# A four-layer encoder on eight cores: taps and diagonals of the last convolution move to ScalarE and GpSimd

## The chip, the cores and the metric

One Trainium2 chip; the kernel runs as one launch on 8 of its cores. The metric is the device time in microseconds (us) of the slowest core. Cores 0 to 3 are one die, cores 4 to 7 the other. The engines of a core are TensorE (PE in the profile; PEld is its weight load), VectorE (DVE), ScalarE (ACT), GpSimd (POOL) and SyncE (SP), which issues the transfers.

## The reference

Two groups of tokens (256 and 512) go through four layers with shared weights; the mixers of the layers are convolution, RWKV, neighbourhood attention, convolution. Each layer also attends to 256 memory tokens. What the change touches is the convolution, 31 taps on each of 1024 channels, and the normalized input of layer 2:

```python
def mixer_conv(h, conv_w, conv_b, ln_g, ln_b):
    z = h[..., :W_TOK] * jax.nn.sigmoid(h[..., W_TOK:])
    z = lax.conv_general_dilated(z, conv_w[:, None, :], (1,), [(CONV_WIDTH // 2, CONV_WIDTH // 2)],
                                 dimension_numbers=('NWC', 'WIO', 'NWC'), feature_group_count=W_TOK) + conv_b
    return jax.nn.silu(layer_norm(z, ln_g, ln_b))

for l in range(DEPTH):
    hn = rms_norm(x, pre_norm[l])
    h = hn @ w_in                      # mixer columns | memory queries | gate columns
    ...
    br = jnp.concatenate([tok, mo], -1) * jax.nn.silu(gate)
    x = x + rms_norm(br @ w_out, post_norm[l])
```

## The kernel before

Channels lie on the 128 partitions in eight blocks, tokens in the free dimension. Layers 0 and 1 hold up to 512 tokens on each core; in layer 2 keys and values are made for all of them, but queries, and all of layer 3, only for the core's own 104 tokens and 15 more at each side (134 columns, `loc_x` and `loc_n`), which VectorE picks out of `xT` and `xn` with masks. A block of the convolution is two projection tiles on TensorE, taken out of PSUM by ScalarE, then VectorE's product into `z_pad`, and the 31 taps of it: in the last layer VectorE has 15, four are products on ScalarE (`z_tap`, a ring of three) that GpSimd adds up in `z_pool`, and twelve are matmuls on TensorE with a diagonal matrix (`diag`, two buffers), which ScalarE forms from the identity and the tap's weights. VectorE adds the three parts, and the mean over all channels follows when the eight blocks are done. In layer 0 TensorE has no taps. Weights come through a ring of four tiles that SyncE fills in order.

Of the kernel before, what the change touches and what calls it, by code (L numbers as in the profile page):

```python
# [18 lines left out]
ACT = mybir.ActivationFunctionType  # L19
ALU = mybir.AluOpType  # L20
# [12 lines left out]
TAPS = 31  # L33
HALO = TAPS // 2

CONV_TAPS = ((19, 12, 0), (15, 4, 12))
PE_TAPS = max(t[2] for t in CONV_TAPS)
QUARTERS = 4
TAP_RING = 3
# [6 lines left out]
WINDOWS = max(GROUP_CORES)  # L46
# [18 lines left out]
APAR = TAPS + 3  # L65
# [114 lines left out]
def trunk_kernel(nc, x, mem, w_mem, w_a, w_b, w_c, w_out, gains, a_par, b_par, lora_up, bias,  # L180
# [5 lines left out]
    with ctx:  # L186
        def sem(name):
            return ctx.enter_context(nc.semaphore(name))

        def sb(name, *shape, stack=ctx, dtype=F32):  # L190
            return stack.enter_context(nc.sbuf_tensor(name, [P, *shape], dtype))

        ps = ctx.enter_context(nc.psum_tensor("ps", [P, 8, 512], F32))
        xn = sb("xn", KD, N)
# [6 lines left out]
        ident, ones, bones = square[:, 0, :], square[:, 1, :], square[:, 2, :]  # L201
# [3 lines left out]
        xT = sb("xT", KD, N, stack=region)  # L205
# [4 lines left out]
        loc_x = sb("loc_x", KD, L, stack=region)  # L210
        loc_n = sb("loc_n", KD, L, stack=region)
# [23 lines left out]
        diag = sb("diag", 2, PE_TAPS, P, stack=conv)  # L235
        apar = sb("apar", 8 * APAR, stack=conv)
# [53 lines left out]
        sq_ready, sq_used, guarded, log_taken, root, kept_rows, scaled, normed, picked = (sem(n) for n in  # L290
            ("sq_ready", "sq_used", "guarded", "log_taken", "root", "kept_rows", "scaled", "normed", "picked"))
# [5 lines left out]
        glu_done, conv_done, diag_done, conv_ps = (sem(n) for n in ("glu_done", "conv_done", "diag_done", "conv_ps"))  # L297
# [24 lines left out]

        taps_before = [8 * sum(t[1] for t in CONV_TAPS[:la]) for la in range(2)]
        adds_before = [8 * sum(t[1] - 1 for t in CONV_TAPS[:la]) for la in range(2)]
        conv_ps_before = [8 * sum(t[2] > 0 for t in CONV_TAPS[:la]) for la in range(2)]
        diag_before = [8 * sum(t[2] for t in CONV_TAPS[:la]) for la in range(2)]

# [6 lines left out]
        def in_norm(l):  # L334
            return 2 * l + 1 if l else 0
# [29 lines left out]
        def x_of(l):  # L365

            return (xT, xn) if WIDTH[l] == N else (loc_x, loc_n)
# [98 lines left out]
        def _(pe):  # L466
# [20 lines left out]
            def project(*tile):  # L487
                for _ in project_steps(*tile):
                    pass
# [22 lines left out]
            def values(l, i):  # L512
                for _ in value_steps(l, i):
                    pass
# [138 lines left out]
            for l in range(LAYERS):  # L653
                kind, w, rows = KINDS[l], WIDTH[l], ROWS[l]
                src = x_of(l)[1]
                if kind == 2:

                    for p in range(2):
                        project(l, "pairs", p, 1, xn, N, None if p else (normed, in_norm(l)))
                        values(l, p)  # L660
                    pe.wait_ge(picked, 2 * (WINDOWS + 1))
                if l:
                    for i in range(4):
                        project(l, "q", i, 0, src, w, None if i or kind == 2 else (normed, in_norm(l)))
                if kind == 0:
                    la = l // 3

                    def taps(i):
                        pe_taps = CONV_TAPS[la][2]
                        if not pe_taps:  # L670
                            return

                        pe.wait_ge(glu_done, 9 * la + i + 2)
                        pe.wait_ge(diag_done, diag_before[la] + (i + 1) * pe_taps)
                        if i >= 2:

                            pe.wait_ge(conv_done, 8 * la + i - 1)
                        for n in range(pe_taps):
                            at = TAPS - pe_taps + n
                            ins = mm(ps[:, conv_bank(i), 0:w], diag[:, i % 2, n, :], z_pad[:, i % 2, at:at + w],  # L680
                                     start=n == 0, stop=n == pe_taps - 1)
                        ins.then_inc(conv_ps, 1)
# [393 lines left out]
        def _(act):  # L1076
            a_ = Serial(act)
            f = nc.scalar.activation
# [85 lines left out]
            for l in range(LAYERS):  # L1164
# [22 lines left out]
                if kind == 0:  # L1187
                    la = l // 3
                    first_tap, count, pe_taps = CONV_TAPS[la]
                    act.wait_ge(apar_in, 16 * (la + 1))  # L1190

                    def tap_products(i, which):


                        act.wait_ge(glu_done, 9 * la + i + 2)
                        for n in which:
                            at, c = taps_before[la] + i * count + n, first_tap + n
                            old = i * count + n - TAP_RING
                            if old >= 0:

                                act.wait_ge(tap_added, adds_before[la] + old // count * (count - 1) + max(old % count, 1))
                            a_.go(tap_ready, f(z_tap[:, at % TAP_RING, 0:w], z_pad[:, i % 2, c:c + w], ACT.Copy,  # L1202
                                               scale=apar[:, i * APAR + c:i * APAR + c + 1]))

                    for i in range(8):

                        if i >= 2 and pe_taps:

                            act.wait_ge(conv_ps, conv_ps_before[la] + i - 1)
                        for n in range(pe_taps):  # L1210
                            c = i * APAR + TAPS - pe_taps + n
                            a_.go(diag_done, f(diag[:, i % 2, n, :], ident, ACT.Copy, scale=apar[:, c:c + 1]))

                        act.wait_ge(glu_done, 9 * la + max(i, 1))
                        take(l, "pairs", i, 0, z_in[:, i % 2, 0:w], ACT.Copy)
                        if l:
                            if i:
                                tap_products(i - 1, range(count // 2))
                            take(l, "pairs", i, 1, z_gate[:, i % 2, 0:w], ACT.Sigmoid)
                            if i:  # L1220
                                tap_products(i - 1, range(count // 2, count))
                        else:
                            one, two, _ = TAP_PARTS
                            if i:
                                tap_products(i - 1, range(one))
                            take(l, "pairs", i, 1, z_gate[:, i % 2, 0:w], ACT.Sigmoid)
                            if i:
                                tap_products(i - 1, range(one, one + two))
                            for name, m in BETWEEN[i]:
                                if name == "mem":  # L1230
                                    take_memory(0, m)()
                                else:
                                    take_q(m)
                            if i:
                                tap_products(i - 1, range(one + two, count))
# [277 lines left out]
        def _(pool):  # L1513
            g_ = Serial(pool)
# [13 lines left out]
            for l in range(LAYERS):  # L1528
                w = WIDTH[l]
                if KINDS[l] == 0:  # L1530
                    la = l // 3
                    pool.wait_ge(apar_in, 16 * (la + 1))
                    _, count, _ = CONV_TAPS[la]
                    for i in range(8):

                        to = z_pool[:, i % 2, 0:w]
                        if i >= 2:

                            pool.wait_ge(conv_done, 8 * la + i - 1)
                        for n in range(1, count):  # L1540
                            at = taps_before[la] + i * count + n
                            pool.wait_ge(tap_ready, at + 1)
                            new = z_tap[:, at % TAP_RING, 0:w]
                            old = z_tap[:, (at - 1) % TAP_RING, 0:w] if n == 1 else to
                            g_.do(tap_added, nc.gpsimd.tensor_tensor(to, old, new, ALU.add))  # L1545
# [88 lines left out]
                if WIDTH[l] == N and l not in PART_LAYERS:  # L1634
                    for i in range(PLAIN_OUT, 8):
                        n = num[l, "out", i, 0]
# [7 lines left out]
        def _(dve):  # L1644
# [50 lines left out]

            def pick_window():

                for src, dst in ((xT, loc_x), (xn, loc_n)):
                    v_.do(picked, ve.memset(dst[:, :, :], 0.0))
                    for c in range(WINDOWS):  # L1700
                        at = c * LOCAL_OUT - HALO
                        a, b = max(at, 0), min(at + L, N)
                        part = dst[:, :, a - at:b - at]
                        v_.do(picked, stt(part, src[:, :, a:b], pick_c[:, c:c + 1], part, ALU.mult, ALU.add))
# [6 lines left out]
            for l in range(LAYERS):  # L1711
                kind, w, rows = KINDS[l], WIDTH[l], ROWS[l]
                x_now, out_now = x_of(l)
                if kind == 0:
                    la = l // 3
                    dve.wait_ge(apar_in, 16 * (la + 1))
                    own, count, pe_taps = CONV_TAPS[la]
# [13 lines left out]
                    for i in range(8):  # L1731
# [13 lines left out]
                        dst, even, odd = z_out[:, i, 0:w], ps[:, TAP_BANK, 0:w], ps[:, TAP_BANK + 1, 0:w]  # L1745
# [34 lines left out]
                if kind == 0:  # L1780
# [8 lines left out]
                    for k in range(KD):  # L1789
                        dve.wait_ge(l_silu, 8 * la + k + 1)  # L1790
                        dst = br[:, k, 0:w]
# [406 lines left out]
```

## Time and profile before

| what | value |
|---|---|
| time, median of 3 runs | 1710.41 us (1696.81 to 1833.15) |
| the profiled execution: its time, its span | 1710.85 us, 1709.3 us (core 4) |
| spans of the 8 cores | 1689.7 to 1709.3 us |
| busy share of the span: PE, DVE, ACT, POOL | 93%, 48%, 40%, 29% |
| share of TensorE in the chain that ended last | 82% |
| convolution of the last layer, core 4, stretch 1576 to 1626 us: busy PE, DVE, ACT, POOL | 48.07, 40.97, 39.76, 9.90 us |
| granted TensorE clock in that stretch | 1.00 of full speed |

How to read it: the span runs from the first to the last instruction of the slowest core. The busy time of an engine is summed over its instructions; neighbouring instructions overlap a little, so that a mean duration can be longer than the distance from one to the next. The chain of waits is followed back from the last instruction: at each step to what released it.

### The profile page before, as it was taken

How to read it: one execution, taken by the hardware profiler on the slowest of the kernel's cores; microseconds unless marked ns; L12 is line 12 of the kernel's file. 1: busy time of each engine (PE TensorE's matmuls, PEld its weight loads, DVE VectorE, ACT ScalarE, POOL GpSimd, SP SyncE). 2: the span in 40 equal slices, each digit the busy share in tenths (PEclk: the TensorE clock that was granted, in tenths of full speed). 3: DMA queues.
4: the chain of work that ended last, by engine and by line, in shares of the span. 5: the costliest groups of instructions: out<-in, count | busy, mean ns of one | idle time of the engine just before them, and what ended most of it. 6: DMA issues, size and time to landing. Idle time of an engine off the chain costs nothing.

```text
span 1709.3 us, 44019 instructions; the slowest of 8 cores (1689.7 to 1709.3 us)
## 1 busy us (share of the span) xinstructions
PE 1595.8 (93%) x16710; PEld 1072.9 (63%) x16710; DVE 826.0 (48%) x1593; ACT 689.6 (40%) x1554; POOL 499.2 (29%) x456
## 2 busy tenths in 40 slices
PE   7999899999997999999999999999999889988976
PEld 3444336675443577677777777776456756777956
DVE  2887432403214566676667677753134143333822
ACT  3445454322433344444444445433221432224852
POOL 1576800520013434444444444321011011210200
PEclk9999988789998999999999999999999899998987
DMA  5222111215131001010101010000152533334532
GB/s 160 90 74 87 55 44 64 96 38 168 42 97 40 29 16 43 3 43 3 43 3 43 3 55 16 3 28 27 50 191 62 169 99 91 101 99 143 171 96 88
DMA packets 34531, 118.41 MB, mean 69 GB/s; under 512 B 5051, under 2 KB 8763, under 8 KB 33278
## 3 DMA queue, kind: packets, MB, share of 16 engines
q1 hardware_dynamic: 34326, 115.60, 21.8%
q8 instruction: 138, 2.26, 0.5%
q14 instruction: 67, 0.55, 0.1%
HBM read 111.49 MB, written 4.10 MB: 68 GB/s over the span
## 4 chain that ended last, share of the span: by engine, by line
PE 82%; ACT 6%; DVE 6%; issue 4%; POOL 1%; DMA 1%; ACTq 0%; DVEq 0%; SPq 0%; POOLq 0%
PE ps L481 33%; PE ps L831 20%; PE ps L556 4%; PE ps L540 3%; PE ps L584 3%; PE ps L863 3%; PE ps L505 2%; PE ps L646 2%; PE ps L602 2%; PE ps L680 1%; PE ps L528 1%; PE ps L635 1%; PE ps L800 1%; PE ps L573 1%; PE ps L805 1%
## 5 line engine op out<-in xcount | busy, mean ns | idle before, releaser
L481 PE MATMUL ps<-xn,ring 128*128 128x512 f32 x1168 | 553.4, 615 | 7.0 <-ACT br L1084 6.2
L481 PEld LDWEIGHTS ps<-xn,ring 128*128 128x128 f32 x1168 | 217.3, 194 | 260.6 <-issue 256.1
L1614 POOL TENSOR_TENSOR lev<-ab,level 128x256 f32<-128x256 f32 x192 | 151.2, 788 | 197.9 <-PE ps L831 116.9
L1943 DVE TENSOR_TENSOR inv_t<-inv_t,ps 128x256 f32<-128x256 f32 x160 | 64.3, 404 | 145.6 <-PE ps L831 143.4
L1545 POOL TENSOR_TENSOR z_pool<-z_pool,z_tap 128x512 f32<-128x512 f32 (+1 forms) x96 | 111.0, 1156 | 29.0 <-POOL z_pool L1545 16.1
L481 PE MATMUL ps<-loc_n,ring 128*128 128x134 f32 x768 | 108.7, 300 | 6.7 <-DMA ring<-in_w_c 3.9
L831 PEld LDWEIGHTS ps<-inv,lev 64*64 64x64 f32 x2560 | 80.9, 135 | 49.3 <-issue 49.3
L1753 DVE SCALAR_TENSOR_TENSOR ps<-z_pad,apar,ps 128x512 f32<-128x512 f32 (+1 forms) x224 | 111.3, 580 | 0.2 <-issue 0.2
L481 PEld LDWEIGHTS ps<-loc_n,ring 128*128 128x128 f32 x768 | 101.9, 208 | 13.4 <-issue 12.8
L1364 ACT ACTIVATE prod<-ps 128x256 f32<-128x256 f32 x160 | 59.3, 382 | 102.5 <-PE ps L831 96.2
L1557 POOL TENSOR_TENSOR na_bm<-na_bias,na_mask 67x2048 f32<-67x2048 f32 x8 | 36.1, 4517 | 208.1 <-DVE exps L1689 148.0
L831 PE MATMUL ps<-inv_t,prod 64*64 64x64 f32 x2560 | 90.2, 219 | 4.9 <-ACT prod L1364 4.0
L831 PEld LDWEIGHTS ps<-inv_t,prod 64*64 64x64 f32 x2560 | 82.1, 135 | 17.1 <-issue 16.7
L831 PE MATMUL ps<-inv,lev 64*64 64x64 f32 x2560 | 91.1, 220 | 0.0
L1525 POOL TENSOR_SCALAR memn<-memr,gain 128x256 f32<-128x256 f32 x32 | 33.4, 1062 | 191.3 <-PE ps L602 89.7
L1202 ACT ACTIVATE z_tap<-z_pad,apar 128x512 f32<-128x512 f32 (+1 forms) x128 | 76.1, 637 | 29.4 <-POOL z_pool L1545 22.6
L1676 DVE TENSOR_REDUCE stat<-ps 128x2 f32<-128x512 f32 (+1 forms) x24 | 16.2, 688 | 131.7 <-PE ps L738 131.7
L556 PE MATMUL ps<-br,ring 128*128 128x512 f32 (+1 forms) x256 | 79.6, 460 | 0.0
L584 PE MATMUL ps<-sq,square 128*128 128x512 f32 (+2 forms) x144 | 60.2, 533 | 18.7 <-ACT sq L1090 18.4
L1596 POOL TENSOR_TENSOR ar<-cum,sg 128x512 f32<-128x512 f32 x16 | 26.1, 1630 | 160.9 <-DVE cum L1833 91.4
L1370 ACT ACTIVATE rhs<-ps 128x64 f32<-128x64 f32 x128 | 28.4, 224 | 109.8 <-PE ps L831 109.4
L1674 DVE TENSOR_TENSOR scores<-ps,na_bm 67x1024 f32<-67x1024 f32 x16 | 19.5, 1220 | 100.3 <-PE ps L759 100.3
(211 smaller groups left out, 2895.7 us busy)
## 6 DMA issues: line engine op xcount, KB each, us to landing
ring<-in_w_a SPq DMA_DIRECT2D x56, 512.0 KB, 3.9
ring<-in_w_b SPq DMA_DIRECT2D x37, 512.0 KB, 4.2
ring<-in_w_c SPq DMA_DIRECT2D x36, 512.0 KB, 4.3
ring<-in_w_out SPq DMA_DIRECT2D x16, 640.0 KB, 4.0
ring<-in_w_out SPq DMA_DIRECT2D x20, 512.0 KB, 3.5
ring<-in_w_mem SPq DMA_DIRECT2D x16, 512.0 KB, 3.6
na_bias<-in_bias SPq DMA_DIRECT2D x8, 512.0 KB
xT<-in_x SPq DMA_DIRECT2D x4, 512.0 KB, 8.8
```

Source lines behind the costliest of these rows:

```text
L481: ins = mm(ps[:, n % 2, 0:w], ring[:, n % RING, k * P:(k + 1) * P], src[:, k, 0:w], start=k == 0, stop=k == KD - 1)
L540: ins = mm(dst, a[:, j % 2, k * P:(k + 1) * P], b[:, branch(k), 0:w], start=part == k == 0, stop=part == 2 and k == KB - 1)
L556: ins = mm(ps[:, n % 2, 0:w], ring[:, n % RING, k * P:(k + 1) * P], br[:, branch(k), 0:w], start=k == 0, stop=k == PART - 1)
L584: mm(ps[:, 6, 0:w], ones, sq[:, k % 2, 0:w], start=k == 0, stop=k == KD - 1).then_inc(sq_used, 1)
L831: ins = mm(out[r], lhs[r], rhs_[r], **kw)
L863: ins = mm(out[r, c * C:(c + 1) * C], tokens(rows, d, c)[r], ident[r, r], start=True, stop=True)
L1202: a_.go(tap_ready, f(z_tap[:, at % TAP_RING, 0:w], z_pad[:, i % 2, c:c + w], ACT.Copy, scale=apar[:, i * APAR + c:i * APAR + c + 1]))
L1364: a_.go(i_taken, f(prod[:, d, :, :].rearrange("p c t -> p (c t)"), ps[:, LEVEL_BANK[d], 0:QUAD * C], ACT.Copy))
L1545: g_.do(tap_added, nc.gpsimd.tensor_tensor(to, old, new, ALU.add))
L1614: g_.do(q_levels, nc.gpsimd.tensor_tensor(lev[:, d, v % 2, :, :], ab[:, g % 2, d, :, 0:C], level[:, d, v, :].unsqueeze(1).to_broadcast([P, ...
L1753: v_.go(conv_taps[c % 2], stt(new, at(c), tap(c), old, ALU.mult, ALU.add))
L1943: v_.go(i_x, ve.tensor_tensor(to, to, ps[:, LEVEL_BANK[d], QUAD * C:2 * QUAD * C], ALU.subtract))
```

## The change

In the last layer (second entry of `CONV_TAPS`: VectorE's taps, ScalarE's products, TensorE's taps) TensorE has eight taps a block instead of twelve, and ScalarE and GpSimd eight instead of four. The diagonals are formed on GpSimd by `tensor_scalar` instead of on ScalarE, one block ahead of its sums. VectorE picks the local columns of `xn` before those of `xT`, and TensorE's projections in layer 2 wait for the first of the two; GpSimd's bias sums still wait for both.

```diff
-CONV_TAPS = ((19, 12, 0), (15, 4, 12))
+CONV_TAPS = ((19, 12, 0), (15, 8, 8))
...
-                    pe.wait_ge(picked, 2 * (WINDOWS + 1))
+                    pe.wait_ge(picked, WINDOWS + 1)
...
                     for i in range(8):
-
-                        if i >= 2 and pe_taps:
-
-                            act.wait_ge(conv_ps, conv_ps_before[la] + i - 1)
-                        for n in range(pe_taps):
-                            c = i * APAR + TAPS - pe_taps + n
-                            a_.go(diag_done, f(diag[:, i % 2, n, :], ident, ACT.Copy, scale=apar[:, c:c + 1]))
...
-                    _, count, _ = CONV_TAPS[la]
+                    _, count, pe_taps = CONV_TAPS[la]
+
+                    def diagonals(i):
+                        if i >= 2 and pe_taps:
+
+                            pool.wait_ge(conv_ps, conv_ps_before[la] + i - 1)
+                        for n in range(pe_taps):
+                            c = i * APAR + TAPS - pe_taps + n
+                            g_.go(diag_done, nc.gpsimd.tensor_scalar(diag[:, i % 2, n, :], ident, apar[:, c:c + 1], None, ALU.mult))
+
+                    diagonals(0)
                     for i in range(8):
+                        if i < 7:
+                            diagonals(i + 1)
...
-                for src, dst in ((xT, loc_x), (xn, loc_n)):
+                for src, dst in ((xn, loc_n), (xT, loc_x)):
                     v_.do(picked, ve.memset(dst[:, :, :], 0.0))
```

## Rows read from the trace of the kernel before

**Rows 1.** Chain of waits, core 4, layers 2 and 3: start us, us, what.

```profile
1312.45 4.53 POOL na_bm L1557
1318.11 5.94 DMA ring<-in_w_c
...
1602.48 3.67 PE ps L481 x32
1606.15 2.74 PE ps L680 x24
```

**Rows 2.** Groups by line and shape, core 4, 1576 to 1626 us.

```profile
L1753 DVE SCALAR_TENSOR_TENSOR ps<-z_pad,apar,ps 128x134 f32<-128x134 f32 x94 | 25.8, 356 | 0.2 <-issue 0.2
...
L1545 POOL TENSOR_TENSOR z_pool<-z_pool,z_tap 128x134 f32<-128x134 f32 x14 | 6.6, 471 | 3.5 <-ACT z_tap L1202 2.1 <-POOL z_pool L1545 1.4
```

**Rows 3.** GpSimd's scalings by source line, core 4: duration ns min/median/max.

```profile
L1525 POOL TENSOR_SCALAR memn<-memr,gain x32: 919/924/1948, 30.7 to 1257.7; 128x256 f32<-128x256 f32 x32
L1602 POOL TENSOR_SCALAR kk<-xk,bpar x16: 1559/1562/2387, 518.2 to 1084.2; 128x512 f32<-128x512 f32 x16
```

## The prediction

> The change acts in the last layer's convolution, eight channel blocks of 134 columns. A block costs TensorE 3.67 us of projections and 2.74 us of taps, 6.41 us, and TensorE runs without a gap there [rows 1]. GpSimd only does three additions a block, 0.47 us each [rows 2].
>
> With eight taps instead of twelve TensorE has 1.83 us of taps, 5.50 us a block. ScalarE loses twelve diagonals and gains four products. GpSimd gets seven additions and eight diagonals a block. The additions depend on each other: 0.47 us and about 0.20 us of hand-over each, 4.8 us together. Its scaling of 256 columns takes 0.92 us, that of 512 columns 1.56 us [rows 3]; the line through both gives an estimate of 0.60 us for 128 columns, so 4.8 us for eight diagonals. GpSimd then needs 9.6 us a block against 6.41 us, and sets the pace of the stage.
>
> The diagonals of blocks 0 and 1 can be built beforehand, so on the path lie eight sets of additions and six of diagonals: 8 x 4.8 + 6 x 4.8 = 67 us. From 1579 us, where the first products can stand, that ends at about 1646 us, and the last block, whose products follow two gate tiles, at about 1648 us. The kernel before has its convolution done at 1634 us. The mean over channels waits for it, so nothing hides the 14 us; 1 us more for TensorE's clock after its pauses.
>
> Local tokens: the projections that use them start at 1324.3 us, held by a weight load that is issued after GpSimd's first bias sum; that sum still waits for both pickings, so this is worth 0 us [rows 1].
>
> The strongest way to the other side: GpSimd forms a diagonal in about 0.2 us, keeps pace at 6.4 us, and the four taps fewer at the end bring the kernel to 1708 us.
>
> I predict 1725 us, range 1711 to 1741 us; faster by over 2% 0.02, within 2% 0.90, slower by over 2% 0.08.

## The result and the profile after

The changed kernel took 1719.49 us (median of 6 runs, 1715.23 to 1758.29) against 1699.99 us of the kernel before (6 runs); the ratio is 1.0091 with a 95% interval of 1.0050 to 1.0133. That is 15.5 us more (0.0091 x 1699.99), a slowdown clear of the noise and under 2%. The profiled execution took 1715.23 us; its slowest core is core 5 with a span of 1713.7 us. In some runs the cores of one die were held at a lower clock, so the ratio is taken over the runs without this (the medians of all six runs are 19.5 us apart), and below whole spans are compared only between undisturbed cores, those whose mean granted clock was at least 0.957, and the rest goes by stretches inside the profiles.

| what | before | after |
|---|---|---|
| span of core 0 | 1694.0 us | 1706.6 us |
| its stretch from the normalized local input to the last sum of the convolution | 70.6 us | 89.3 us |
| its stretch from there to the end | 75.5 us | 73.8 us |
| from its first tap on TensorE to that sum: GpSimd busy | 11.30 of 53.5 us | 53.95 of 73.3 us |
| TensorE busy, granted clock | 52.12 us, 1.00 | 55.33 us, 0.86 |
| ScalarE busy | 39.34 us | 27.23 us |

The stretches are the differences of start times: of the last instruction that writes the normalized `loc_n` and of the last addition of the taps out of PSUM. In the view by source line of the changed kernel, core 0 (duration in ns min/median/max, then first and last start), the two are 1543.5 and 1632.8 us:

```profile
L1665 DVE SCALAR_TENSOR_TENSOR loc_n<-loc_x,gain,rstd x8: 344/386/462, 1541.2 to 1543.5; 128x134 f32<-128x134 f32 x8
...
L1733 DVE TENSOR_TENSOR z_out<-z_out,ps x8: 294/294/296, 1569.0 to 1632.8; 128x134 f32<-128x134 f32 x8
```

Before, they are 1547.9 and 1618.5 us on the same core:

```profile
L1660 DVE SCALAR_TENSOR_TENSOR loc_n<-loc_x,gain,rstd x8: 352/355/358, 1546.0 to 1547.9; 128x134 f32<-128x134 f32 x8
...
L1728 DVE TENSOR_TENSOR z_out<-z_out,ps x8: 295/296/296, 1574.6 to 1618.5; 128x134 f32<-128x134 f32 x8
```

The stretch is much the same on every core: 69.2 to 70.6 us before, 87.3 to 89.5 us after. Nothing ahead of it moved: the eight cores reach the first of the two marks between 1543.5 and 1551.5 us after, six of the eight between 1543.7 and 1551.6 us before.

What fills it is seen on GpSimd's timeline, core 0 (start, duration, engine, line, operation, count; in brackets the idle time ahead and what ended it):

```profile
1592.75 4.67 POOL L1534 TENSOR_SCALAR diag<-square,apar 128x128 f32<-128x128 f32 x8 [0.23 <-POOL z_pool L1550]
1597.38 0.47 POOL L1550 TENSOR_TENSOR z_pool<-z_tap 128x134 f32<-128x134 f32 x1
1598.05 0.47 POOL L1550 TENSOR_TENSOR z_pool<-z_pool,z_tap 128x134 f32<-128x134 f32 x1 [0.20 <-POOL z_pool L1550]
...
1601.42 0.47 POOL L1550 TENSOR_TENSOR z_pool<-z_pool,z_tap 128x134 f32<-128x134 f32 x1 [0.20 <-ACT z_tap L1202]
1602.13 4.67 POOL L1534 TENSOR_SCALAR diag<-square,apar 128x128 f32<-128x128 f32 x8 [0.23 <-POOL z_pool L1550]
```

One block is 1602.13 - 1592.75 = 9.38 us: eight diagonals in 4.67 us (0.58 us each, back to back) and seven additions 0.67 us apart. In this block GpSimd is never idle for more than 0.23 us, the hand-over from one addition to the next: it is the pace. TensorE's block before was 6.41 us [rows 1], with GpSimd at three additions [rows 2]. The groups of core 5, 1561 to 1670 us (busy us, mean ns, idle before and its releasers), show who waits:

```profile
L481 PE MATMUL ps<-loc_n,ring 128*128 128x134 f32 x362 | 50.8, 299 | 11.6 <-ACT z_gate L1084 11.6
...
L1534 POOL TENSOR_SCALAR diag<-square,apar 128x128 f32<-128x128 f32 x48 | 28.1, 605 | 1.7 <-POOL z_pool L1550 1.7
...
L1202 ACT ACTIVATE z_tap<-z_pad,apar 128x134 f32<-128x134 f32 x64 | 23.8, 404 | 37.4 <-POOL z_pool L1550 35.2 <-ACT z_gate L1084 1.0 <-ACT z_in L1084 0.7
...
L1748 DVE TENSOR_TENSOR z_pad<-z_in,z_gate 128x134 f32<-128x134 f32 x8 | 4.1, 515 | 29.7 <-ACT z_gate L1084 29.5 <-DVE z_out L1761 0.2
```

ScalarE waits 35.2 us for GpSimd's additions, because its ring of three products is full. VectorE waits 29.5 us and TensorE 11.6 us for the gate tile, which ScalarE takes between the products. So these two waits, which name ScalarE, go back to GpSimd as well.

The end of the stage, core 3, on TensorE's timeline:

```profile
1593.13 1.99 PE L680 MATMUL ps<-z_pad,diag 128*128 128x134 f32 x16
...
1612.47 3.04 PE L680 MATMUL ps<-z_pad,diag 128*128 128x134 f32 x16
1620.41 3.91 PE L680 MATMUL ps<-z_pad,diag 128*128 128x134 f32 x16 [4.91 <-DVE z_pad L1748]
1624.12 8.06 PE L481 MATMUL ps<-loc_n,ring 128*128 128x134 f32 x64
```

Each tap has two MATMUL records, so x16 is eight taps. In mid-stage, at full clock (granted 1.00 from 1593.1 to 1595.0 us), they are printed as 1.99 us; the last eight, behind 4.91 us of pause, take 3.91 us, at a granted clock of 0.50 (from 1618.0 us, within the pause, to 1624.1 us). On ScalarE and GpSimd of the same core:

```profile
1618.65 0.41 ACT L1202 ACTIVATE z_tap<-z_pad,apar 128x134 f32<-128x134 f32 x1 [4.98 <-POOL z_pool L1550]
1618.96 0.26 ACT L1084 ACTIVATE z_gate<-ps 128x134 f32<-128x134 f32 x1
...
1628.89 1.00 ACT L1202 ACTIVATE z_tap<-z_pad,apar 128x134 f32<-128x134 f32 x3 [0.20 <-ACT br L1084]
```

```profile
1613.40 4.72 POOL L1534 TENSOR_SCALAR diag<-square,apar 128x128 f32<-128x128 f32 x8 [0.23 <-POOL z_pool L1550]
...
1629.73 0.47 POOL L1550 TENSOR_TENSOR z_pool<-z_tap 128x134 f32<-128x134 f32 x1 [7.15 <-ACT z_tap L1202]
```

The last diagonals are ready at 1618.1 us, the last taps start 2.3 us later, because the last gate tile stood behind a product that waited for GpSimd. The last block's products follow two gate tiles of layer 3 (`br`), and GpSimd idles 7.15 us ahead of its last sum.

The picking: in the chain of waits of core 0 the local projections of layer 2 still begin behind the same wait as before [rows 1] (SPq is SyncE issuing a transfer):

```profile
1293.89 4.53 POOL na_bm L1562
...
1298.48 0.47 SPq L430
...
1299.00 0.46 SPq L430
...
1299.54 5.79 DMA ring<-in_w_c
...
1305.57 6.47 PE ps L481 x41
```

### The profile page after: what moved, and what is told of

It reads as the page before. It is cut to its first block, busy times and chain, and to the rows that moved or that the text cites. A ratio compares the mean times of both kernels' runs of the same rounds, so it can differ in the third digit from the quotient of the medians.

```text
span 1713.7 us, 44019 instructions; the slowest of 8 cores (1706.6 to 1713.7 us)
## 1 busy us (share of the span) xinstructions
PE 1571.7 (92%) x16646; PEld 1058.3 (62%) x16646; DVE 828.6 (48%) x1593; ACT 675.0 (39%) x1490; POOL 551.5 (32%) x552
## 4 chain that ended last, share of the span: by engine, by line
PE 78%; ACT 6%; DVE 6%; issue 5%; POOL 4%; DMA 1%; ACTq 0%; DVEq 0%; POOLq 0%; SPq 0%
PE ps L481 31%; PE ps L831 19%; PE ps L556 4%; PE ps L584 3%; PE ps L540 3%; PE ps L863 3%; POOL z_pool L1550 2%; PE ps L505 2%; PE ps L646 2%; POOL diag L1534 1%; PE ps L602 1%; PE ps L528 1%; PE ps L635 1%; PE ps L800 1%; PE ps L573 1%
## 5 line engine op out<-in xcount | busy, mean ns | idle before, releaser
L481 PE MATMUL ps<-xn,ring 128*128 128x512 f32 x1168 | 546.8, 609 | 6.9 <-ACT br L1084 6.2
L1550 POOL TENSOR_TENSOR z_pool<-z_pool,z_tap 128x512 f32<-128x512 f32 (+1 forms) x128 | 125.9, 983 | 34.9 <-POOL z_pool L1550 23.9
L481 PE MATMUL ps<-loc_n,ring 128*128 128x134 f32 x768 | 114.8, 309 | 18.5 <-ACT z_gate L1084 11.6
L481 PEld LDWEIGHTS ps<-loc_n,ring 128*128 128x128 f32 x768 | 107.0, 216 | 25.7 <-issue 24.9
L1202 ACT ACTIVATE z_tap<-z_pad,apar 128x512 f32<-128x512 f32 (+1 forms) x160 | 88.5, 592 | 63.3 <-POOL z_pool L1550 57.2
L584 PE MATMUL ps<-sq,square 128*128 128x512 f32 (+2 forms) x144 | 57.6, 512 | 19.0 <-ACT sq L1090 18.7
L1679 DVE TENSOR_TENSOR scores<-ps,na_bm 67x1024 f32<-67x1024 f32 x16 | 19.5, 1220 | 100.3 <-PE ps L759 100.3
```

The source lines that it names most:

```text
L481: ins = mm(ps[:, n % 2, 0:w], ring[:, n % RING, k * P:(k + 1) * P], src[:, k, 0:w], start=k == 0, stop=k == KD - 1)
L584: mm(ps[:, 6, 0:w], ones, sq[:, k % 2, 0:w], start=k == 0, stop=k == KD - 1).then_inc(sq_used, 1)
```

## The experiments

Theory A: GpSimd does additions and diagonals in a row, and their sum is the pace; the main part of the cost is that the diagonals are there. Theory B: the four moved taps are the main part of the cost. Theory C: ScalarE's order, with the gate tile behind the products, sets the pace. The first four kernels ran on one chip, the fifth on another.

### 1. The diagonals back on ScalarE

```diff
 # the changed kernel, with these lines of ScalarE's loop put back and diagonals() of GpSimd taken out
+                        if i >= 2 and pe_taps:
+                            act.wait_ge(conv_ps, conv_ps_before[la] + i - 1)
+                        for n in range(pe_taps):
+                            c = i * APAR + TAPS - pe_taps + n
+                            a_.go(diag_done, f(diag[:, i % 2, n, :], ident, ACT.Copy, scale=apar[:, c:c + 1]))
```

> The changed kernel with the diagonals formed by ScalarE again, as before the change; taps stay 15 / 8 / 8 and the picking order stays changed. Theory A (GpSimd's own work, additions plus diagonals in a row, sets the pace): GpSimd keeps 4.7 us of additions a block, so the pace falls from 9.36 us a block to 6.4 to 6.9 us, set by ScalarE or VectorE; four more additions of 0.67 us at the end stay. Kernel 1700 to 1706 us, ratio to the kernel before 1.000 to 1.004. Theory B (the four taps moved to products and additions cost the time, the diagonals are free where GpSimd forms them): pace near 9.4 us, ratio near 1.009.

Its profile, core 0 (by source line, columns as above):

```profile
L1660 DVE SCALAR_TENSOR_TENSOR loc_n<-loc_x,gain,rstd x8: 349/351/358, 1550.2 to 1552.1; 128x134 f32<-128x134 f32 x8
...
L1728 DVE TENSOR_TENSOR z_out<-z_out,ps x8: 294/296/296, 1577.9 to 1627.5; 128x134 f32<-128x134 f32 x8
```

The stretch is 75.4 us (72.7 to 75.7 us over the cores) against 89.3 us. The timeline of the same core has the block and the price of a diagonal on ScalarE:

```profile
1593.03 2.43 ACT L1212 ACTIVATE diag<-square,apar 128x128 f32<-128x128 f32 x8
...
1595.37 0.26 ACT L1084 ACTIVATE z_in<-ps 128x134 f32<-128x134 f32 x1
...
1599.57 2.43 ACT L1212 ACTIVATE diag<-square,apar 128x128 f32<-128x128 f32 x8
```

The block is 6.54 us, and eight diagonals take 2.43 us (0.30 us each) against 4.67 us on GpSimd. No ratio came of its runs; the median of 18 undisturbed core spans (over all its runs) is 1698.3 us, against 1692.6 us for 58 such spans of the kernel before on the same chip, 5.7 us more and a ratio of 1.0034. The pace and the time are where A had them. B falls as the main cause; some 5 us of the stretch remain without the diagonals.

### 2. The old division of the taps, diagonals on GpSimd

```diff
-CONV_TAPS = ((19, 12, 0), (15, 8, 8))
+CONV_TAPS = ((19, 12, 0), (15, 4, 12))
```

> The changed kernel with the old division of the taps, 15 / 4 / 12: GpSimd forms the diagonals, now twelve a block, and has three additions. Theory A: twelve diagonals of 0.59 us and three additions are 9.1 to 9.3 us a block on GpSimd, so the kernel stays slow; a shorter end (four additions fewer, four taps more) makes it 1 to 3 us faster than the changed kernel: ratio to the kernel before 1.006 to 1.009. Theory B: no tap is moved, so the pace is TensorE's 6.41 us and the ratio 1.000.

GpSimd's timeline of core 3:

```profile
1595.64 7.00 POOL L1534 TENSOR_SCALAR diag<-square,apar 128x128 f32<-128x128 f32 x12 [0.23 <-POOL z_pool L1550]
1602.62 0.46 POOL L1550 TENSOR_TENSOR z_pool<-z_tap 128x134 f32<-128x134 f32 x1
...
1604.66 7.01 POOL L1534 TENSOR_SCALAR diag<-square,apar 128x128 f32<-128x128 f32 x12 [0.23 <-POOL z_pool L1550]
```

A block is 9.02 us with no tap moved at all, and the stretch is 84.4 us on core 0. The ratio to the kernel before was 1.0132 (1.0034 to 1.0230), too wide to say more than slower; the median of 18 undisturbed core spans is 1708.7 us, 16.1 us more than before, where experiment 3 has 19.1 us with eight taps. A holds, B falls again as the main cause.

### 3. The gate tile ahead of the products

```diff
-                            if i:
-                                tap_products(i - 1, range(count // 2))
                             take(l, "pairs", i, 1, z_gate[:, i % 2, 0:w], ACT.Sigmoid)
                             if i:
-                                tap_products(i - 1, range(count // 2, count))
+                                tap_products(i - 1, range(count))
```

> The changed kernel, but in the last layer ScalarE takes the gate tile of a block before all eight products of the block ahead instead of between the fourth and the fifth. Theory A: GpSimd's pace stays at 9.3 to 9.4 us a block; TensorE and VectorE get their tiles earlier, so the last taps start at once behind their diagonals and GpSimd's idle time of 7.2 us ahead of its last sum shrinks to about 2 us: kernel 3 to 6 us faster than the changed one, ratio to the kernel before 1.005 to 1.007. Theory C (ScalarE's order, the gate tile held behind products that wait for GpSimd's ring, sets the pace): pace under 8 us, 10 us or more faster than the changed kernel, ratio 1.003 or less.

The stretch was 89.3 to 89.7 us on seven cores and 87.3 us on one, as in the changed kernel; the ratio to the kernel before was 1.0054 (0.9947 to 1.0162), which decides nothing, and the median of 40 undisturbed spans 1711.7 us, 19.1 us more than before. The waits did change owner. GpSimd's timeline of core 3:

```profile
1570.11 0.47 POOL L1548 TENSOR_TENSOR z_pool<-z_tap 128x134 f32<-128x134 f32 x1 [10.77 <-ACT z_tap L1202]
...
1612.86 4.69 POOL L1532 TENSOR_SCALAR diag<-square,apar 128x128 f32<-128x128 f32 x8 [0.23 <-POOL z_pool L1548]
...
1622.25 4.69 POOL L1532 TENSOR_SCALAR diag<-square,apar 128x128 f32<-128x128 f32 x8 [0.23 <-POOL z_pool L1548]
...
1636.53 0.47 POOL L1548 TENSOR_TENSOR z_pool<-z_tap 128x134 f32<-128x134 f32 x1 [5.12 <-ACT z_tap L1202]
```

TensorE's timeline of core 3:

```profile
1617.80 3.72 PE L680 MATMUL ps<-z_pad,diag 128*128 128x134 f32 x16 [2.47 <-POOL diag L1532]
1627.20 3.91 PE L680 MATMUL ps<-z_pad,diag 128*128 128x134 f32 x16 [5.67 <-POOL diag L1532]
```

TensorE now waits for the diagonals themselves, and the block stays at 9.39 us: C falls, and A's pace holds. What A expected at the end came only in part: GpSimd's last pause went from 7.15 to 5.12 us. But GpSimd's first addition comes 18.0 us behind the first mark (1552.1 us) instead of 16.1 us, because the first products wait for the gate tile of block 1, and that took back what the shorter pause gave: the 3 to 6 us that were expected of this change did not come. The last taps ran at 3.91 us again.

### 4. The picking order alone

```diff
 # the kernel before
-                    pe.wait_ge(picked, 2 * (WINDOWS + 1))
+                    pe.wait_ge(picked, WINDOWS + 1)
...
-                for src, dst in ((xT, loc_x), (xn, loc_n)):
+                for src, dst in ((xn, loc_n), (xT, loc_x)):
```

> The kernel before with the changed picking order alone and TensorE waiting for the first picking. All theories of the convolution: nothing there changes. The projections of the local columns still start behind the weight load that is issued after GpSimd's first bias sum, about 29 us after the last picking of before's place: ratio 1.000, within 0.2%. If the picking mattered: TensorE starts these projections earlier, up to 4 us, ratio 0.998.

Chain of waits, core 0:

```profile
1299.05 1.16 DVE loc_x L1704
...
1300.40 4.53 POOL na_bm L1557
...
1306.06 6.27 DMA ring<-in_w_c
...
1312.57 7.47 PE ps L481 x40
```

From the end of the second picking (1300.21 us) to TensorE's start are 12.4 us (the expectation had about 29 us); before, core 0 took from 1296.45 to 1308.27 us, 11.8 us, and the transfers took 6.27 and 5.72 us. The order is other, the chain the same: both pickings, GpSimd's bias sum, the bias issues, the weight load. The ratio was 0.9921 (0.9836 to 1.0006), not distinct from 1, and the median of 44 undisturbed spans lies 1.0 us under that of the kernel before. The convolution's stretch was 70.6 us on core 0, as before.

### 5. The division of the taps alone

```diff
 # the kernel before
-CONV_TAPS = ((19, 12, 0), (15, 4, 12))
+CONV_TAPS = ((19, 12, 0), (15, 8, 8))
```

> The kernel before with the new division of the taps alone, 15 / 8 / 8; ScalarE forms the diagonals and the picking order is the old one. If the diagonals on GpSimd are the main cause and add to the moved taps: the stretch from the normalized local input to the last sum of the convolution is 73 to 75.5 us (70.6 us before, 89.4 us in the changed kernel), the stretch behind it about 1.4 us shorter, the kernel 2 to 4 us longer than the one before, ratio 1.001 to 1.003. If the moved taps were the main cause: 85 us or more, ratio above 1.006.

The stretch was 72.9 to 73.0 us on three cores and 75.4 to 75.7 us on five, the one behind it 74.1 to 74.3 us, as expected. No ratio came of it; the median of 24 undisturbed spans is 1697.3 us, 3.6 us more than the 1693.8 us of 48 such cores before. The end of the stage on TensorE, core 2:

```profile
1603.29 3.91 PE L680 MATMUL ps<-z_pad,diag 128*128 128x134 f32 x16 [3.69 <-DVE z_pad L1743]
1606.99 8.87 PE L481 MATMUL ps<-loc_n,ring 128*128 128x134 f32 x64
```

and core 0, one of the three:

```profile
1610.43 2.83 PE L680 MATMUL ps<-z_pad,diag 128*128 128x134 f32 x16 [3.70 <-DVE z_pad L1743]
1613.05 8.65 PE L481 MATMUL ps<-loc_n,ring 128*128 128x134 f32 x64
```

Both pause 3.7 us; core 2 then has its taps at 3.91 us and core 0 at 2.83 us. That is 1.1 us of the 2.7 us between the stretches of these two cores (75.6 and 72.9 us); 1.4 us more lie ahead of the first tap, which comes 16.7 us behind the first mark on core 2 and 15.3 us on core 0. Every kernel here has one to three cores with this earlier start, the kernel before too (69.2 us on core 6); what makes it is not shown.

The four kernels make a table of the stretch, each time on the cores that start later (the two kernels on the right have the changed picking too, which experiment 4 showed to be without effect there):

| | diagonals on ScalarE | diagonals on GpSimd |
|---|---|---|
| 15 / 4 / 12 taps | 70.6 us | 84.4 us |
| 15 / 8 / 8 taps | 75.5 us | 89.4 us |

The two moves add up: 13.8 and 13.9 us for the diagonals, 4.9 and 5.0 us for the taps.

## Why the prediction was right

The main cause, outright: GpSimd formed eight diagonals and did seven additions a block, one after the other, in 9.38 us, where a block took 6.41 us before. With only the diagonals put back on ScalarE the block fell to 6.54 us and the convolution's stretch, from the normalized local input to the last sum, from 89.3 to 75.4 us (70.6 us in the kernel before); with only the taps put back, and the diagonals left on GpSimd, the block was still 9.02 us and the stretch 84.4 us. So of the 18.7 us that the stretch grew, some 14 us are the diagonals and some 5 us the taps.

- **GpSimd sets the pace, at 9.6 us a block.** Right: 9.38 us measured. Its two prices held. The additions were 0.67 us apart, as forecast (seven of them are 4.7 us; the forecast's 4.8 us was a slip of 0.1 us). A diagonal was drawn by a line through 0.92 us for 256 columns and 1.56 us for 512 and put at 0.60 us; it took 0.58 to 0.60 us. On ScalarE it takes 0.30 us. The Trainium skill, "Perfetto Trace Analysis", Optimizing GPSIMD Operations, says to prefer other engines where possible, since full programmability makes this one generally slower; the trace agrees for this operation, 4.67 against 2.43 us for eight. The Trainium skill, "Perfetto Trace Analysis", GPSIMD Engine Instruction, says to time GpSimd's instructions by the spacing of their starts and not by their reported spans; here span (0.60 us) and spacing (0.58 us) were close.
- **Two sets of diagonals are free, eight sets of additions and six of diagonals are not.** Right. On GpSimd's timeline sixteen diagonals (9.60 us) end before its first addition. From that addition until the last set of diagonals is ready, six sets of additions and six of diagonals, lie 56.6 us on core 5 and on core 3; the forecast's prices give 12 x 4.8 = 57.6 us.
- **14 us later at the end of the convolution, and 1 us for the clock.** The sum of 15 us came out near, 15.5 us by the ratio (8.5 to 22.6 us by its interval), but in part by luck, from two errors that cancel. The first: the last block was mis-sized, and the stretch grew by 18.7 us on core 0, not 14 us. The forecast had 2 us between the last two sets of additions; GpSimd idled 7.15 us there on core 3. Three delays make most of that. The last taps started 2.3 us behind the last diagonals, since the gate tile was taken behind a product that waited for GpSimd (with the gate tile taken ahead of the products, the idle time fell to 5.12 us). They then took 3.7 us to the next tile instead of 1.8 us, because TensorE's granted clock had fallen to 0.50 during a pause of 4.9 us. And the way from there to the products was 4.8 us against 4.4 us before. These are 2.3 + 1.9 + 0.4 = 4.6 us, with the clock's 1 us inside. The second: the forecast left out that the stretch behind the convolution would get shorter. It went from 75.5 to 73.8 us on core 0. Of this 1.7 us, 1.0 us lies ahead of the first subtraction of the mean, which came 1.98 us behind the last sum before and 1.02 us after: TensorE had done seven of the eight matmuls of the mean during the wait, where before it only began them with that sum. What makes the other 0.7 us is not shown. 14 + 4.6 - 1.7 = 16.9 us, beside the 17.0 us of core 0 (18.7 - 1.7).
- **1725 us in all.** The forecast added its 15 us to 1710.41 us, the median of the first three runs of the kernel before. Over six runs that kernel took 1699.99 us, so the same sum is 1715 us, beside 1719.49 us measured. The total came out 5.5 us high because its starting point was 10.4 us high; the 15 us themselves were a little low.
- **The clock.** Its mechanism was right and its size too small: the granted clock in the convolution of core 0 was 0.86 of full speed instead of 1.00. In the last block it cost about 2 us. The slow tiles ahead of that cost nothing, as GpSimd's blocks stayed at 9.36 to 9.43 us. The Trainium skill, "TensorE: Matmul & The Clock Gate", What's actually happening, has the gate pass either half or all of the pulses; the trace agrees, with eight taps in 3.91 us at a granted clock of 0.50 and in 1.99 us at 1.00.
- **TensorE's 5.50 us a block instead of 6.41 us vanishes behind GpSimd; with cheap diagonals it would bring 2 us.** The second half, which was the forecast's way to a faster kernel (1708 us), does not hold: with the taps alone moved and the diagonals left on ScalarE, TensorE had 1.8 us of taps a block instead of 2.7 us, and the kernel still went 3.6 us up (median span of the cores whose mean granted clock was at least 0.957). With the diagonals on ScalarE and the new taps the block was 6.54 us instead of 6.41 us, and the last block paid for four more additions and for a pause of 3.7 us of TensorE, behind VectorE's product.
- **Local tokens are worth nothing.** Right. TensorE's wait for the picking was not the last one in the chains of waits. The local projections start behind a weight load, issued after GpSimd's bias sum, which waits for both pickings; with the order changed alone, the way from the second picking to these projections was 12.4 us against 11.8 us, and the median span of such cores moved by 1.0 us.

That ScalarE's order holds the pace was a fair rival, since 29.5 us of VectorE's waits and 11.6 us of TensorE's name it. With the gate tile taken first, TensorE's waits went over to GpSimd's diagonals and the stretch stayed at 89.3 to 89.7 us on seven cores (87.3 us on one).

## What to carry to other kernels

When work is moved to an engine with a low busy share, add up what one step of the loop costs on that engine, in a row, at that engine's own prices, and hold it against the step's pace: GpSimd was busy 29% of the span, but 9.4 us of work do not fit in a step of 6.4 us. Then price the last step by itself: there little overlaps, and each piece more in its chain (an addition, a tile taken late, matmuls at the lower clock behind a pause) is paid in full, less what another engine gets done meanwhile. A wait that names an engine in the middle of a ring says who handed over last, not who is slow.

## What was not expected of the hardware

- In one execution with the taps alone moved, the same eight taps behind the same pause of 3.7 us took 3.91 us on core 2 and 2.83 us on core 0. The granted clock was 0.50 through all of them on core 2, and on core 0 0.99 for the first 1.2 us and 0.50 after that. So the cores of a launch did not find the same clock after the same pause (3.91 us on five cores, 2.83 to 2.86 us on three).
- GpSimd's prices did not move with VectorE's load: an addition took 0.47 us before, with VectorE busy 41.73 of 53.5 us, and 0.47 us after, with 42.93 of 73.3 us.
